# Splitting the output weights two rows a step, in four steps in place of five, in the input projection of a hybrid encoder layer

## What was changed

One table is changed. Before, rows 0 and 1 belong to step 5, rows 2 and 3 to step 6, row 4 to step 7, rows 5 and 6 to step 8, row 7 to step 9. Now step 5 has none, and steps 6 to 9 have two each.

```
-    out_rounds = {tiles: (0, 1), tiles + 1: (2, 3), tiles + 2: (4,), tiles + 3: (5, 6), tiles + 4: (7,)}
+    out_rounds = {tiles + 1: (0, 1), tiles + 2: (2, 3), tiles + 3: (4, 5), tiles + 4: (6, 7)}
```

## What the kernel has to compute

```
h  = RMSNorm(x)
proj = h @ w_in                       # 1024 x 4096: q, f_fwd, f_bwd, v, g, dq, dk, dv
x += concat(hgrn2(q, f_fwd, f_bwd, v) * silu(g), diff_attention(dq, dk, dv)) @ w_out
x += memory_cross_attention(RMSNorm(x), RMSNorm(mem))       # 256 memory rows per group
x += hier_moe(RMSNorm(x))             # top-1 of 4 groups, top-2 of 8 experts, SwiGLU
y  = RMSNorm(x)
```

## The kernel as it stood

| | us |
|---|---|
| median of 3 runs | 2001.85 |
| lowest, highest | 1999.59, 2004.70 |
| the profiled execution | 2004.49 |
| its span in the trace | 2002.8 |
| TensorE busy in it | 1911.1 |
| mean granted clock of TensorE | 0.983 |

### Profiler output for the unedited kernel

One profiled execution on the slowest core, in us unless ns is written; L12 is line 12 of the kernel. 1 busy time (PEld: TensorE's weight loads), 2 busy tenths in 40 slices (PEclk: granted clock), 3 DMA queues, 4 the chain that ended last, 5 costly groups with the idle time before them and its releaser, 6 DMA issues. The chain is left out here.

```text
span 2002.8 us, 33163 instructions
## 1 busy us (share of the span) xinstructions
PE 1911.1 (95%) x11584; PEld 1583.5 (79%) x11584; DVE 1471.0 (73%) x2097; ACT 1225.3 (61%) x1962; POOL 280.1 (14%) x390
## 2 busy tenths in 40 slices
PE   7989999997999899999998999999999999999995
PEld 6878888886888666778887888887888888888882
DVE  5347766777999688887311455578999999999985
ACT  5452466526899598643222333236888888888873
POOL 0120012210000121111000000000222222222210
PEclk9999999998999999999999999989999999999997
DMA  5493234577665641344335322337999999999998
GB/s 195 163 323 117 100 121 147 189 238 242 209 209 181 216 140 62 105 140 138 118 116 168 112 100 95 148 133 276 377 387 385 385 378 381 380 386 384 397 367 330
DMA packets 183961, 452.53 MB, mean 226 GB/s; under 512 B 21088, under 2 KB 105440, under 8 KB 157984
## 3 DMA queue, kind: packets, MB, share of 16 engines
q1 hardware_dynamic: 150448, 346.44, 48.2%
q0 software_dynamic: 33392, 104.50, 14.2%
HBM read 364.88 MB, written 99.61 MB: 232 GB/s over the span
## 5 line engine op out<-in xcount | busy, mean ns | idle before, releaser
L113 PE MATMUL cross_ot_ps<-w_w_high,cross_o_high 128*128 128x512 f32 x528 | 213.8, 405 | 3.7 <-DVE w_w_low L3035 2.2
L115 PE MATMUL cross_ot_ps<-w_w_high,cross_o_low 128*128 128x512 f32 x528 | 207.3, 393 | 0.0
L3035 DVE TENSOR_TENSOR cross_low_up<-cross_raw_up,w_w_high 128x2048 fp32r<-128x2048 f32 x66 | 148.3, 2288 | 9.8 <-ACT w_w_high L2802 9.6
L3035 DVE TENSOR_TENSOR w_w_low<-cross_raw_gate,w_w_high 128x2048 fp32r<-128x2048 f32 x68 | 152.3, 2278 | 0.0
L3035 DVE TENSOR_TENSOR cross_low_down<-cross_raw_down,w_w_low 128x2048 fp32r<-128x2048 f32 x64 | 143.5, 2283 | 0.0
L2802 ACT ACTIVATE w_w_high<-cross_raw_gate 128x2048 fp32r<-128x2048 f32 x68 | 126.2, 1907 | 0.0
L113 PEld LDWEIGHTS cross_ot_ps<-w_w_high,cross_o_high 128*128 128x128 f32 x528 | 100.0, 189 | 29.1 <-DVE w_w_low L3035 7.4
L2802 ACT ACTIVATE w_w_high<-cross_raw_up 128x2048 fp32r<-128x2048 f32 x66 | 122.5, 1908 | 0.3 <-issue 0.3
L2802 ACT ACTIVATE w_w_low<-cross_raw_down 128x2048 fp32r<-128x2048 f32 x64 | 118.9, 1913 | 0.0
L115 PEld LDWEIGHTS cross_ot_ps<-w_w_high,cross_o_low 128*128 128x128 f32 x528 | 100.1, 190 | 21.6
L114 PE MATMUL cross_ot_ps<-w_w_low,cross_o_high 128*128 128x512 f32 x264 | 104.6, 396 | 0.0
(11 more groups left out here) (547 smaller groups left out, 5473.1 us busy)
## 6 DMA issues: line engine op xcount, KB each, us to landing
cross_raw_gate<-in_w_gate_dram SPq DMA_DIRECT2D x66, 1024.0 KB, 7.1
cross_raw_up<-in_w_up_dram SPq DMA_DIRECT2D x66, 1024.0 KB, 10.2
cross_raw_down<-in_w_down_dram SPq DMA_DIRECT2D x64, 1024.0 KB, 9.1
front_pair_raw<-in_w_in_dram SPq DMA_DIRECT2D x9, 1024.0 KB, 6.9
cross_y_kept<-y_rows SPq DMA_DIRECT2D x16, 512.0 KB, 9.7
front_raw<-in_w_in_dram SPq DMA_DIRECT2D x10, 512.0 KB, 5.2
k_t<-front_staged POOLq DMA_DIRECT2D x20, 256.0 KB, 2.4
lf_t<-front_staged_lf POOLq DMA_DIRECT2D x20, 256.0 KB, 2.9
```

The source lines that it names most:

```text
L113: pe.matmul(out, lhs[0], rhs[0], start=first, stop=False)
L115: return pe.matmul(out, lhs[1], rhs[0], start=False, stop=last)
L3035: dve.tensor_tensor(w_low[s][:, cols], raw[s][:, cols], w_high[s][:, cols].bitcast(F32), ALU.subtract).then_inc(w_low_done[s], 1)
```

## Measured

The kernel now needs 1.1% more time.

The changed kernel took 2024.76 us (median of 4 runs, 2023.78 to 2027.61) against 2001.01 before (4 runs beside them), a ratio of 1.0114 (95% interval 1.0100 to 1.0128). The forecast was 2025 us, slower.

The account below looks back on a forecast made before the run. TensorE, busy 95%, bounds the kernel, so its idle time counts: two rounds of 26.8 us and 2.3 of clock start step 10 23.8 us late, +22.9 from step 14; on the 2001.85 median 2025 us, range 2013 to 2034.

Parts of the forecast that it names:

- SyncE's list turns the moved stores into late tiles: SyncE's queue: memory tiles 2 and 3 load behind waits for stored rows; two rounds of 26.8 us delay steps 8, 9.
- three signs of being wrong: Tile 2 asked for before 112, step 9's transposition before 145, or stage's end moving much less than step 10's start.
- The leg of 16.04 us: From VectorE's clamp, through sigmoid, roundings, subtractions and stores, to SyncE's issue of the memory tile's load: 16.04 us per round.
- The load at 7.6 us: Memory tile's load in each round, taken as 7.6 us, from 3.5 on quiet queues and 7.6 and 10.2 beside stores.
- light transfers: Rival: without step 5's stores, queues quiet enough for the shortest transfer times everywhere; +8.3, 2010 us; 12%.
- the quiet 3.5 us: Time of a memory tile's load on quiet queues before the change, the lower bound for the load.
- The clock's 2.3 us: TensorE's step 9 runs at a slower clock after idling, 14.11 us in place of 11.77.
- The tail at 186.2: VectorE's first sums over the tokens, behind step 9 and all stores, start at 186.2, 22.9 us late.
- step 14 at +22.9: Step 14 takes the later of TensorE's lateness, 22.5, and that of VectorE's and ScalarE's work, 22.9 us.
- It lasts: Later work in the stage and the transfers before its end barrier shift alike, so no gain is counted there.
- The likeliest rival to the contrary: No change: lateness taken up in the barrier's 10 us and step 14's 1.27, transfers light; 2002 us within 6; 3%.

Follow-up runs that it names:

- With the rows first: Against the changed kernel: in steps 6 to 9 the two rows are rounded, subtracted and stored ahead of the step's sigmoid; 2008.55 us, 1.0036 to the kernel before.
- the fifth experiment: Against the kernel before: its table kept, SyncE loads memory tile 2 ahead of weight rows 2 and 3, tile 3 ahead of rows 4 and 5; 2006.39 us, 1.0021.

## Afterwards

### Why the prediction was right

*SyncE's list turns the moved stores into late tiles.* Shown: the list was changed alone, and of the waits of 15.2 and 12.4 us the first went and 5.1 us of the second stayed; with the same table and list the rows were handled earlier in their steps, and the two shrank to 9.6 and 5.5. None of the prediction's three signs of being wrong appeared: tile 2 was asked for at 116.32, step 9's transposition came at 154.04, and step 10 started 23.2 us late (168.55 against 145.36), the stage's end 23.0.

*The leg of 16.04 us, read off step 5.* From the clamp at 100.31 to the load at 116.32 it was 16.01. Taking a whole leg from another step, in the same order on each engine, kept all the small waits in it; the store's landing came out the same too, 6.6 us.

*The load at 7.6 us.* Issue to landing of the two tiles' loads, after:

```profile
DMA to landing us min/median/max: 7.7/7.7/7.7
...
DMA to landing us min/median/max: 7.6/7.6/7.6
```

So 7.6 was the right choice and "light transfers" was wrong: load and store together took 14.3 us, and these 512 KB took more than twice the quiet 3.5 us. By the fit of the Trainium skill's page "DMA: Bandwidth & Descriptors" ("Anatomy of one DMA — SWDGE (gpsimd) path") they would take 3.2 us, an estimate that the measured 7.6 and 7.7 do not bear out; the fit is of transfers that GpSimd issues, and the prediction took it for SyncE's load too. The reason that the prediction gave for 7.6 and against 10.2, the store of 'g' rows, is not shown. With the rows first, tile 3's load left at 130.27, right behind such a store (issued at 129.73, landed 6.4 us later), and took 6.9 us. What made the 10.2 of before stays open, and that 7.6 came out is in part luck.

*The clock's 2.3 us.* Somewhat more: step 9, from its transposition at 154.04 to step 10's first product at 168.55, took 14.51 against 11.77 at the full clock, 2.7 us, behind 12.37 us of idle time and at a granted clock of 0.81. Windows of TensorE after the change, steps 7 to 9, against the earlier trace rows:

```profile
100.11:127.20 27.09, 11.93 (x58) 0.78 0.69 235
127.20:154.04 26.84, 14.47 (x57) 0.75 0.56 195
154.04:168.60 14.56, 14.56 (x57) 0.81 0.48 173
```

*The tail at 186.2, step 14 at +22.9.* The sums started at 185.56 (186.6 with the 1.06), step 14 at 212.63, 22.3 later than before and 23.4 with the 1.06. It still waited 0.40 us: both sides arrived together, as worked out (22.5 and 22.9). But the 186.2 is met by two errors that cancel. Row 7's load left as worked out (169.8, or 170.8 with the 1.06), yet landed in 6.5 us, not 8.3; and from row 7's rounding at 176.27 to the sums it took 9.3 us, not 7.1, since its last store landed in 6.0 us against 3.8 before.

*It lasts.* `hgrn`'s first product starts at 490.6 against 467.6, +23.0, and the attention's first product with the values (L2279) at 707.8 against 684.7, +23.1. The spans differ by 19.2 only (2022.0 and 2002.8): from the last of the router's products (L3291) to the first transposition of an expert's hidden rows (L3348) it took 42.1 us in the execution of before, and 38.4 to 40.3 in all others, the changed kernel and the experiments. The profiled execution of before was a long one there, which accounts for the profiles differing by less than the medians, whose difference is 23.75. The likeliest rival to the contrary, that the barrier's wait takes it up, fails by the earlier trace rows's counterpart: 10.5 us.

*How close 2025 is to 2024.76.* Closer than the working deserves. The change was forecast at +22.9 us and measured at 23.75, and the forecast started from a median of 2001.85, where the four runs beside the changed kernel gave 2001.01. The two differences cancel.

### What to carry to other kernels

When work is moved in a static schedule, look for the queue that was *not* moved: a queue that issues in order, as SyncE's does here, turns a wait for the moved work into a wait for everything listed behind it. Price such a loop by reading one whole leg of it from a place in the trace where the same sequence already runs, and check how many steps lay between its ends before and how many now. And a wait that looks like too much work in a step can go by doing the same work earlier in the step, where its engine sat idle.

### What I had not expected of the hardware

Making a load earlier cost more than it gave in the fifth experiment. With two 512 KB loads ahead of it on SyncE's queue, row 2's load took 12.1 us to land in place of 10.2, ScalarE could use it at 114.78 in place of 112.10, and the kernel took some 4 us longer.
